# Second feed-forward: gate and up columns of the narrow group in shared chunks, low parts written over the raw chunks, and a load ring of eighteen slots

### What does this kernel compute?

```python
D_MODEL = 1024
SEQ = 1024
D_FF = 2816
FFN_RES_WEIGHT = 0.5

def swiglu(h, w_gate, w_up, w_down):
    return (jax.nn.silu(h @ w_gate) * (h @ w_up)) @ w_down
...
        h = modulate(rms_norm(x, norm_ffn2[l]), sh3, sc3)
        x = x + FFN_RES_WEIGHT * g3[:, None, :] * swiglu(h, ffn2_gate[l], ffn2_up[l], ffn2_down[l])
    return rms_norm(x, norm_final)
```

### What was edited?

Three things are changed together. The gate and up columns of the first, narrow group stand side by side in four chunks of 512-column pieces, so that one product makes both; their results lie in one PSUM bank, up in its right half. Low parts are written in place over their raw chunk, and TensorE reads them there. The space of `w_lo` becomes raw slots: the ring has 18 slots, 9 in `h`, 4 in the former `w_lo`, 3 in `w_raw`, then 2 more in the former `w_lo` where weights of the output projection lie until it is done. A slot is now free once TensorE is through with its chunk. Twelve semaphores tell of landings, so a load waits for the landing of the one twelve before it.

```diff
-RAW2 = 12
-RAW2_AT_H = 9
+RAW2 = 18
+RAW2_AT_H, RAW2_AT_T, RAW2_AT_W = 9, 4, 3
+RAW2_BEFORE_WO = RAW2_AT_H + RAW2_AT_T + RAW2_AT_W
+RAW2_SEMS = 12
...
-            for what in ("gate", "up"):
-                out += [(what, c, j) for j in range(WIDTHS[c] * KC // D)]
+            for what in ("gate", "up") if c else ("gate",):
+                out += [(what, c, j) for j in range(HALF * KC // D)]
...
+        def lo2(n):
+            return slot2(n, lo2_h, lo2_t, lo2_w)
+
+        def slot2(n, in_h, in_t, in_w):
+            s = n % RAW2
+            if s < RAW2_AT_H:
+                return in_h[:, s, :]
+            s -= RAW2_AT_H
+            if RAW2_AT_T <= s < RAW2_AT_T + RAW2_AT_W:
+                return in_w[:, s - RAW2_AT_T, :]
+            return in_t[:, s if s < RAW2_AT_T else s - RAW2_AT_W, :]
...
+        def up2(c):
+            return ps[:, 6 + c % 2, 0:WIDTHS[c]] if c else ps[:, 0, WIDTHS[0]:HALF]
...
             for n in range(N_SECOND):
-                if n == RAW2_AT_H:
+                if n == RAW2_AT_H + RAW2_AT_T:
                     sp.wait_ge(q_rotated, 1)
+                if n == RAW2_BEFORE_WO:
+                    sp.wait_ge(mixed, NH2)
                 if n >= RAW2:
-                    sp.wait_ge(lo2_split, n - RAW2 + 1)
-                sp.dma_start(raw2(n), wstream2[n]).then_inc(raw2_landed[n % RAW2], 16)
+                    sp.wait_ge(w2_used, n - RAW2 + 1)
+                if n >= RAW2_SEMS:
+                    sp.wait_ge(raw2_landed[n % RAW2_SEMS], 16 * (n // RAW2_SEMS))
+                sp.dma_start(raw2(n), wstream2[n]).then_inc(raw2_landed[n % RAW2_SEMS], 16)
...
             def rows2(what, c):
-                w = WIDTHS[c]
+                w = HALF
...
-                        for term, (hx, wx) in enumerate(((h2_lo, w_hi), (h2_hi, w_lo), (h2_hi, w_hi))):
-                            mm = pe.matmul(ps[:, bank, 0:w], hx[:, k, :], wx[:, s, cols],
+                        for term, (hx, wx) in enumerate(((h2_lo, w_hi[:, s, :]), (h2_hi, lo2(n)), (h2_hi, w_hi[:, s, :]))):
+                            mm = pe.matmul(ps[:, bank, 0:w], hx[:, k, :], wx[:, cols],
...
-                if n == SPLIT - (KC - SPLIT):
-                    dve.wait_ge(mixed, NH2)
-                dve.tensor_tensor(w_lo[:, n % SPLIT, :], raw2(n), w_hi[:, n % SPLIT, :].bitcast(F32),
+                dve.tensor_tensor(lo2(n), raw2(n), w_hi[:, n % SPLIT, :].bitcast(F32),
                                   ALU.subtract).then_inc(lo2_split, 1)
...
-                dve.wait_ge(w2_used, chunks2("up", c)[-1] + 1)
+                dve.wait_ge(w2_used, chunks2("up" if c else "gate", c)[-1] + 1)
...
-                dve.tensor_tensor(u2[:, c % 2, 0:w], sil2[:, c % 2, 0:w], ps[:, 6 + c % 2, 0:w], ALU.mult
+                dve.tensor_tensor(u2[:, c % 2, 0:w], sil2[:, c % 2, 0:w], up2(c), ALU.mult
                                   ).then_inc(u2_done, 1)
```

More of the change, by code:

```diff
@@ L270, in build @@
         raw2_h = sb("raw2_h", [P, RAW2_AT_H, D], F32, h_at)
+        raw2_t = sb("raw2_t", [P, SPLIT, D], F32, t_at + 4 * D * SPLIT)
+        lo2_h = sb("lo2_h", [P, RAW2_AT_H, D], F32R, h_at)
+        lo2_t = sb("lo2_t", [P, SPLIT, D], F32R, t_at + 4 * D * SPLIT)
+        lo2_w = sb("lo2_w", [P, RAW, D], F32R, raw_at)
         pt_sb = sb("pt_sb", [P, 2, D], F32, h_at + 36 * KB)
@@ L429, in build @@
         h2_lo_done = sem("h2_lo_done")
-        raw2_landed = [sem(f"raw2_landed{j}") for j in range(RAW2)]
+        raw2_landed = [sem(f"raw2_landed{j}") for j in range(RAW2_SEMS)]
         hi2_split = sem("hi2_split")
@@ L564, in raw2 @@
         def raw2(n):
+            return slot2(n, raw2_h, raw2_t, w_raw)
+        def lo2(n):
+            return slot2(n, lo2_h, lo2_t, lo2_w)
+        def slot2(n, in_h, in_t, in_w):
             s = n % RAW2
-            return raw2_h[:, s, :] if s < RAW2_AT_H else w_raw[:, s - RAW2_AT_H, :]
+            if s < RAW2_AT_H:
[4 more added lines that the diff above has]
+            return in_t[:, s if s < RAW2_AT_T else s - RAW2_AT_W, :]
         def chunks2(what, c):
             return [n for n, (kind, group, _) in enumerate(STREAM2) if (kind, group) == (what, c)]
+        def up2(c):
+            return ps[:, 6 + c % 2, 0:WIDTHS[c]] if c else ps[:, 0, WIDTHS[0]:HALF]
         block = ctx.enter_context(nc.Block())
@@ L1234, in down2 @@
                 pe.wait_ge(uT_lo_done, c + 1)
-                rows, terms = chunks2("down", c), ((uT_lo, w_hi), (uT_hi, w_lo), (uT_hi, w_hi))
+                rows = chunks2("down", c)
                 def term_product(n, term, b):
                     t = STREAM2[n][2]
-                    ux, wx = terms[term]
-                    return pe.matmul(ps[:, 2 + b, :], ux[:, c % 2, blk(t)], wx[:, n % SPLIT, half(b)],
+                    wh = w_hi[:, n % SPLIT, :]
+                    ux, wx = ((uT_lo, wh), (uT_hi, lo2(n)), (uT_hi, wh))[term]
+                    return pe.matmul(ps[:, 2 + b, :], ux[:, c % 2, blk(t)], wx[:, half(b)],
                                      start=(c == 0 and t == 0 and term == 0),
@@ L1680, in hi2_part @@
                     return
-                act.wait_ge(raw2_landed[n % RAW2], 16 * (n // RAW2 + 1))
+                act.wait_ge(raw2_landed[n % RAW2_SEMS], 16 * (n // RAW2_SEMS + 1))
                 act.wait_ge(*(mix_ready, n + 1) if n < SPLIT else (w2_used, n - SPLIT + 1))
@@ L2295, in second_ffn @@
                     multiply2(c)
-                    lo2_part(up[-1] + SPLIT)
+                    for n in up[-1:]:
+                        lo2_part(n + SPLIT)
                     for n in chunks2("down", c - 1) if c >= 1 else ():
@@ L2377, in second_weights @@
         else:
-            per = D // w
-            rows = (gate if what == "gate" else up)[j * per * P:(j + 1) * per * P, at:at + w]
-            chunks.append(rows.reshape(per, P, w).transpose(1, 0, 2).reshape(P, D))
+            per = D // HALF
+            cols = slice(at, at + w)
+            rows = np.concatenate([gate[:, cols], up[:, cols]], axis=1) if c == 0 else (gate if what == "gate" else up)[:, cols]
+            chunks.append(rows[j * per * P:(j + 1) * per * P].reshape(per, P, HALF).transpose(1, 0, 2).reshape(P, D))
     return np.stack(chunks)
```

### What does the profiler show before the change?

The page is one execution under the profiler, slowest core; times in us unless marked ns, Lnnn a source line. Parts: engine busy times, 40 slices in busy tenths (PEclk is TensorE's granted clock), DMA queues, the critical chain, the costliest instruction groups (busy, mean ns, idle before and its releaser), DMA issues.

```text
span 944.3 us, 10688 instructions; the slowest of 8 cores (938.8 to 944.3 us)
## 1 busy us (share of the span) xinstructions
PE 898.9 (95%) x3946; PEld 718.2 (76%) x3946; DVE 695.8 (74%) x969; ACT 377.6 (40%) x613; POOL 157.2 (17%) x111
## 2 busy tenths in 40 slices
PE   6589999999999999999999999999998999989995
PEld 2368888888888888888888887888887874658884
DVE  3798867858677586786767877678568877379976
ACT  5334116142341432414234142241445445378874
POOL 0000741121311212112121121212216200000000
PEclk9699999999999999999999999999999999999999
DMA  8784111352340422503325034241123529239992
GB/s 255 231 281 144 35 67 51 84 179 71 107 157 23 162 85 96 172 22 117 129 90 176 25 111 134 90 142 37 45 91 111 179 99 306 87 126 314 338 323 101
DMA packets 35943, 127.31 MB, mean 135 GB/s; under 512 B 4098, under 2 KB 5298, under 8 KB 35380
## 3 DMA queue, kind: packets, MB, share of 16 engines
q1 hardware_dynamic: 35748, 126.11, 40.9%
q0 software_dynamic: 144, 0.52, 0.1%
HBM read 126.09 MB, written 2.11 MB: 136 GB/s over the span
## 4 chain that ended last, share of the span: by engine, by line
PE 79%; DVE 11%; DMA 4%; issue 2%; ACT 2%; SPq 1%; POOL 0%; DVEq 0%; POOLq 0%; ACTq 0%
PE ps L780 21%; PE ps L781 21%; PE ps L782 21%; PE ps L1223 6%; PE ps L1240 3%; DMA w_raw<-wstream_in 2%; DVE mod_raw L1790 1%; PE ps L1160 1%; DVE op_lo L1843 1%; DMA x<-xT_in 1%; PE ps L970 1%; PE ps L1088 1%; DVE tt L1880 1%; DVE w_lo L2230 1%; DVE h_lo L1887 1%
## 5 line engine op out<-in xcount | busy, mean ns | idle before, releaser
L1958 DVE SCALAR_TENSOR_TENSOR x<-ps,gate_v,x 128x512 f32<-128x512 f32 x176 | 129.2, 747 | 44.5 <-PE ps L782 44.0
L1340 ACT ACTIVATE op_hi<-s_sums 128x512 fp32r<-128x512 f32 x72 | 44.5, 628 | 206.0 <-PE ps L782 84.9
L780 PE MATMUL ps<-u_lo,op_hi 128*128 128x512 f32 x288 | 112.4, 390 | 0.5 <-DVE u_lo L2016 0.5
L780 PE MATMUL ps<-h_lo,op_hi 128*128 128x512 f32 x288 | 112.2, 390 | 0.2 <-DVE op_lo L1843 0.2
L781 PE MATMUL ps<-u_hi,op_lo 128*128 128x512 f32 x288 | 112.1, 389 | 0.0
L782 PE MATMUL ps<-u_hi,op_hi 128*128 128x512 f32 x288 | 112.1, 389 | 0.0
L782 PE MATMUL ps<-h_hi,op_hi 128*128 128x512 f32 x288 | 112.1, 389 | 0.0
L781 PE MATMUL ps<-h_hi,op_lo 128*128 128x512 f32 x288 | 112.0, 389 | 0.0
L1843 DVE TENSOR_TENSOR op_lo<-s_sums,op_hi 128x512 fp32r<-128x512 f32 x72 | 59.6, 838 | 47.5 <-ACT op_hi L1340 47.3
L1843 DVE TENSOR_TENSOR op_lo<-w_raw,op_hi 128x512 fp32r<-128x512 f32 x90 | 72.8, 809 | 19.0 <-ACT op_hi L1340 17.9
L780 PE MATMUL ps<-t_lo,op_hi 128*128 128x512 f32 x216 | 84.0, 389 | 0.0
(11 more groups left out here) (257 smaller groups left out, 1799.2 us busy)
## 6 DMA issues: line engine op xcount, KB each, us to landing
w_raw<-wstream_in SPq DMA_DIRECT2D x91, 512.0 KB, 5.3
raw_h<-wstream_in SPq DMA_DIRECT2D x51, 512.0 KB, 14.0
late_raw<-w_modT_in SPq DMA_DIRECT2D x48, 512.0 KB, 3.4
mod_raw<-w_modT_in SPq DMA_DIRECT2D x24, 512.0 KB, 7.7
x<-xT_in SPq DMA_DIRECT2D x8, 512.0 KB, 9.5
wo_hi<-wo_in SPq DMA_DIRECT2D x1, 3072.0 KB, 13.4
line_dram<-line_row SPq DMA_DIRECT2D x1, 1536.0 KB, 13.5
w_uq<-uq_in SPq DMA_DIRECT2D x1, 1024.0 KB, 7.3
```

The lines of the kernel that those rows point to most:

```text
L780: pe.matmul(psum, wh, al, start=start, stop=False, **group)
L1340: act.activation(op_hi[:, m % RING, :], op_source(i, m), ACT.Copy).then_inc(hi_split, 1)
L1958: dve.scalar_tensor_tensor(out=x[:, d, half(h)], in0=ps[:, down_bank(i, n), :], scalar=gate_v[:, 0, d:d + 1], in1=x[:, d, half(h)], op0=AL ...
```

### How long did it take before?

| what | value |
|---|---|
| device time, median of 3 | 946.56 us (945.86 to 947.49) |
| the profiled execution's own time | 946.1 us |
| its span on the slowest core (core 5) | 944.3 us |
| spans of cores 0 to 7 | 938.9, 940.6, 940.7, 943.1, 938.8, 944.3, 941.9, 941.8 us |
| mean granted TensorE clock, cores 0 to 7 | 0.98 to 0.982 |
| first product of the second feed-forward, core 5 | 839.01 us |
| last chunk load issued, core 5 | by 912.5 us |
| wait of TensorE for `uT_lo` before down of group 4: cores 5, 3, 6, 2, 7 | 1.67, 1.23, 1.03, 0.90, 0.18 us (none on 0, 1, 4) |
| the same before down of group 5: cores 5, 3, 6, 2, 7, 1, 4, 0 | 1.83, 1.83, 2.10, 1.82, 1.83, 1.73, 1.83, 1.63 us |

### Did it help?

The edit hardly moved the run time (-0.28%).

The kernel after takes 944.44 us (median of 17 runs), the kernel before 947.16 us in the same 17 rounds: ratio 0.9972, 95% interval 0.9965 to 0.9980, so 1.9 to 3.3 us less. The profiled execution after took 944.29 us (before 946.1).

What follows compares the result with a forecast made beforehand. It took TensorE to bound the second feed-forward, with the loads' lead shrinking until waits appear. Savings of 0.2 + 1.67 + 0.2 = 2.1 us from 946.56 gave 944.5 us, range 943.0 to 946.3 us.

Steps and rivals of the forecast that it cites:

- a sum of 2.1 us: Whole kernel: 0.2 us from the narrow group, 1.67 from the wait on the slowest core, 0.2 from the last wait.
- The loads fell behind: Second feed-forward: a chunk loads in 1.57 us but is used in about 1.37, so the loads' lead shrinks over the stage.
- The ring and not the packing gives the lead: Ring lets four more chunks come during the attention, two more after the output projection; packing saves only about 0.2 us.
- The bandwidth is taken as given: Second feed-forward: full DMA engines move 333 GB/s, so 524 KB take 1.57 us.
- The wait before the last but one group was worth 1.67 us: Second feed-forward, slowest core: TensorE's wait for uT_lo before the last but one group's products goes, saving 1.67 us.
- The last wait would shrink by 0.2 us: Last wait of 1.83 us: VectorE is less late, worth about 0.2 us; the last group's turn and split stay.
- Packing would save 0.2 us: Narrow group: 48 products of 256 columns at 0.12 us become 24 of 512 at 0.23, saving about 0.2 us.
- Three chunks more of lead (4.7 us) and 2 us of earlier issue would make 6.6 us: Loads of the second feed-forward: three chunks at 1.57 us plus about 2 us earlier issue match the raw-chunk waits.
- Core 5 would stay last: Across cores: those behind have smaller waits to lose but shorter spans too, so core 5 still finishes last.
- The way to the other side, a start of the stage some 3 us later: Before the stage: fuller DMA windows or needed chunks landing behind extra ones give 949 us; slower was given 0.07.

### Why was the prediction right?

The forecast was 944.5 us, from a sum of 2.1 us; the kernel took 944.44 us, 2.7 us less than the kernel before in the same rounds (1.9 to 3.3). That the two times agree to 0.1 us is luck: the gain was 0.6 us larger than the sum, and the kernel before took 947.16 us in these rounds instead of the 946.56 from which the forecast was subtracted. The mechanism was right, and the terms were each a little off.

Why the time fell: the loads of the second feed-forward no longer fall behind TensorE. On core 5, the slowest core before, the stretch from the first product of the stage to the first of the last group took 92.69 us before and 90.14 after, 2.55 less, and 2.37 of them are waits of TensorE that late chunks had caused.

- **The loads fell behind: right, and the main cause.** A chunk takes 1.57 us to load (524 KB at 333 GB/s) and 1.36 us to use. The 50 chunks from down of group 0 to down of group 5 need 78.5 us of loading; TensorE needs 72.0 us with the 1.41 us of waiting that is left. Before, core 5 took 74.34 us; with the change it takes 71.97 and no engine waits for a chunk. Three observations show a race of these two paces. In the kernel before, at one clock of 1.00, the four cores whose narrow group took 1.2 to 1.4 us longer waited 0 to 0.18 us before the last but one group, the other four 0.90 to 1.67. On chips that granted TensorE only 0.84 to 0.91 of its clock in the mean of this stage, TensorE itself took 77 to 82 us for the 50 chunks, as long as the loads, and there the ring alone brought nothing: 955.07 beside 955.25 us, ratio 0.9997. And with the old ring given 3.1 MB more to load in the stage, the waits came back at a clock of 0.86 (0.7 to 3.1 us before the last but one group, ScalarE 9 to 14 us for chunks), but not before that group on the cores at 0.81.
- **The ring and not the packing gives the lead: right.** The last chunk landed 88.7 us behind the first product of the stage before, 88.4 with packing alone, 83.9 with the larger ring alone and 84.1 with both (means of eight cores). What the ring alone brings in time at a clock of 1.00 was not run; that it is nearly all of the 2.7 us is argued from these landings.
- **The bandwidth is taken as given.** The prediction used 333 GB/s; from 860 to 920 us core 5 moved 329 GB/s before and 330 after, with the DMA engines full. The Trainium skill (DMA: Bandwidth & Descriptors, Specifications) puts the limit of HBM for one core at about 358 GB/s; the trace agrees, staying 8% under it. By that page the 50 chunks (26.2 MB) could not come in under 73 us, an estimate, still above the 72.0 of TensorE.
- **The wait before the last but one group was worth 1.67 us: right in kind, too small in size.** The trace shows 1.67 us of idle time, counted from the end of a product that is still draining. The products lay 2.06 us apart (921.64 to 923.70) where 0.23 is usual, and the pair behind the wait took 0.57 (923.70 to 924.27) where pairs take 0.46: 1.83 + 0.11 = 1.94 us. All of it went.
- **The last wait would shrink by 0.2 us: too small.** It fell from 1.83 to 1.41 us, and is 1.41 on every core after; what stays is the turn and the split of the last group.
- **Packing would save 0.2 us: 0.15.** The narrow group took 7.17 us before and 7.02 after on that core. With packing as the only change the kernel took 955.60 us beside 955.25, ratio 1.0005 (0.9989 to 1.0022): too little to see in the time.
- The parts sum to 1.94 + 0.42 + 0.15 = 2.51 of the 2.55 us.
- **Three chunks more of lead (4.7 us) and 2 us of earlier issue would make 6.6 us: the first part right, the second too large.** 18 chunks instead of 15 were loaded when the stage began, and the last one landed 4.6 us sooner behind the first product. With those three loads held back and the rest of the change kept it landed at 87.9 us, so they make 3.9 of the 4.6; all else, the earlier release of slots included, makes 0.7 and not 2, for the DMA engines were full in the stage before and after. The 6.6 us were matched to the waits of ScalarE for raw chunks, of which the prediction named 5.1 us, the waits for one of the two tiles; with the other (`w_raw`, 1.3 us) they were 6.4. Lead of 4.6 us was enough: no engine waits for a chunk after.
- **Core 5 would stay last: wrong, without harm.** Core 1 was last in the execution profiled after (942.5 us): its granted clock stayed at half for 6.2 us of the stage, that of core 5 for 3.1, and its narrow group took 8.44 us against 6.91 to 7.24 on the seven others. In the 15 executions of the kernel after under 950 us each of seven cores was last at least once, core 5 in two. To name the last core from one trace was to read chance.
- **The way to the other side, a start of the stage some 3 us later, did not come.** The DMA share rose from 0.64 to 0.99 in 800 to 810 us. From the issue of the load of the output projection's weights to the turning of the normed `x` it took either 63.94 to 63.97 us or 65.63 to 65.65, in both kernels, with nothing between. The longer value goes with 3.41 us at half clock between 781 and 788 us, the shorter with none. Four of the eight cores had the longer before, seven after; with packing alone and the old ring six had it, so it does not need the ring. The first product of the stage came 1.1 us later after than before in the mean of the cores, and 0.6 of that is this difference; with one trace of each kernel a small delay by the extra loads is not excluded.

### What carries over to other kernels?

Compare the time to load a chunk with the time to use it, stage by stage: where the loads are slower by a few per cent, the first half of the stage hides it and the waits stand at its end. The cure here was lead, taken from a stretch ahead in which the queue was idle; freeing slots earlier inside the stage gave little, because the queue was already full. The gain showed only at the clock at which TensorE outruns the loads, so look at the granted clock of the stage before comparing variants from different chips, and count what has landed when, which tells variants apart even where the times do not. And price a wait by the distance between the products around it, not by the idle figure alone.

### What did the runs show of the hardware that was not expected?

The granted clock of this dense stage was 1.00 on all eight cores in the traces of the kernels before and after, and 0.81 to 0.94 in stretches of 20 us in all nine later traces, taken on three chips with nearly the same code; on one of them the kernel before took 955 us instead of 947. At 0.81 the products of 512 columns lay 0.263 us apart instead of 0.227. The Trainium skill (TensorE: Matmul & The Clock Gate, Seeing it yourself) says that three cores of a die in dense products bring it to 13/16 of the clock; the stretches at 0.81 agree, those at 1.00 with eight busy cores do not.

At the start of the stage, after waits of 2.6 us for the norm and 1.5 to 1.9 us for its split, TensorE's products come at half pace (0.43 us apart, 1.2 GHz) until 3.0 to 6.2 us behind the first one, differently from core to core, before 0.23 us (2.4 GHz) returns. The long stretch costs a core 1.2 to 1.4 us (narrow group 8.4 against 7.1 us). The same idle time can bring the half clock or not: 2.1 us of idle TensorE near 782 us stood in front of 3.41 us at half clock on 11 of the 16 cores of the two traces, and of none on the other five, and the two cases lie 1.7 us apart, half of the 3.41.
